# The last mixer's gate units ahead of its attention, its gate chains beside the attention, and its modulation units over four column strips

### Which function is being tuned?

```python
mod = silu(c) @ w_mod[layer] + b_mod[layer]        # six vectors of 1024, for c and for c_ctx
h, hc = modulate(rmsnorm_2(x, g), sh1, sc1), modulate(rmsnorm_2(ctx, g), csh1, csc1)
cq, ckv, kpe, hq, hi, hg, ff, fb = split(h @ w_in)     # and the same of hc
o_mla_lat = attend_blocks(q_lat, K, V)                 # 4 heads, 256 queries, 512 keys
for fr, lb_tab, rev in ((ff, lb_fwd, False), (fb, lb_bwd, True)):
    f = lb + (1 - lb) * sigmoid(fr)                    # gates; k = 1 - f, log_f = log(f)
    s_ctx, _ = scan_direction(q_hc, k_c, v_hc, log_f_c, 0, rev)
    _, o_l = scan_direction(q_hl, k_l, v_hl, log_f_l, s_ctx, rev)   # chunks of 64, exp(cumsum(log_f))
    o_h_lat += o_l
lat_out = concat([o_mla_lat, rmsnorm_2(o_h_lat, g_on) * silu(hg)]) @ w_out
x = x + gt1 * lat_out                                  # gt1, and sh2, sc2, gt2 later, are of mod
```

### What was edited?

The two units of the forward gates and the two of the backward gates move ahead of the attention, and the two units of the recurrence's values move behind it. Half of a query or output-gate unit follows each of the first eight attention items. Between the items DVE and ACT do the gate chains, in pieces, with work tiles of their own. A modulation unit in the last mixer becomes 32 products of 64 columns on four strips of 32 output rows, in place of eight products of 256 columns; the weights of these units are laid out for it. The SiLU of the conditioning vectors moves to the start of the mixer. The diff, cut to its core (removed lines of the DVE part are in the functions above):

```diff
+                def gates(d, i):
 
                     step()
                     b = wide(t.wide)
-                    taken(HV[:, :, 256 * i:256 * i + 256], PS[:, b:b + 2, :].rearrange("p a (c f) -> p (a c) f", c=2))
-                    if i == 0:
+                    for s in range(2):
+                        a = act.activation(GK[d][:, s, 2 * i:2 * i + 2, :], PS[:, b:b + 2, s * T:(s + 1) * T], ACT.Copy)
+                    a.then_inc(S["wide_taken"], 1)
+                    t.wide += 1
+
+                for i in range(2):
+                    if i == 1:
                         act.wait_ge(S["csum"], 2)
                         act.activation(RQ, PS[:, 1, 0:T], ACT.Sqrt, bias=vcol("eps", 0), scale=1.0 / 256)\
                             .then_inc(S["crms"], 1)
+                    gates(0, i)
 ...
+                act.wait_ge(S["wide_taken"], 4)
+                act.activation(GK[0], GK[0], ACT.Sigmoid).then_inc(S["sig_ready"], 1)
+                for i in range(2):
+                    gates(1, i)
+                act.wait_ge(S["wide_taken"], t.wide)
+                act.activation(GK[1], GK[1], ACT.Sigmoid).then_inc(S["sig_ready"], 1)
+                act.preload_act_table_set("natural_log_exp_and_others")
+                act.wait_ge(S["roped"], 2)
+                for d in range(2):
+                    act.wait_ge(S["f_ready"], d + 1)
+                    act.activation(GL[d], GK[d], ACT.Ln).then_inc(S["lf_ready"], 1)
 ...
+                def context_decay(d):
+                    act.wait_ge(S["scan_r"], d + 1)
+                    act.activation(RS[d], RS[d], ACT.Exp).then_inc(S["exp_r"], 1)
+
+                def decays(d):
+
+                    b, mid = CB[d], GL[d][:, 1]
+                    act.wait_ge(S["d1_ready"], d + 1)
+                    act.activation(KA[d], mid, ACT.Exp, scale=-1.0).then_inc(S["e1_ready"], 1)
+                    last = 0 if d else CH - 1
+                    act.activation(EL[d], b.rearrange("p h (c t) -> p h c t", c=4)[:, :, :, last], ACT.Exp)\
+                        .then_inc(S["e1_ready"], 1)
+                    act.wait_ge(S["e1_ready"], 4 * d + 2)
+                    act.activation(mid, mid, ACT.Exp).then_inc(S["e1_ready"], 1)
+                    act.activation(b, b, ACT.Exp).then_inc(S["e1_ready"], 1)
+                    act.activation(GL[d][:, 0], GL[d][:, 0], ACT.Exp, scale=-1.0).then_inc(S["e2_ready"], 1)
+
+                for i in range(8):
+                    if i == 2:
+                        context_decay(0)
+                    if i == 4:
+                        decays(0)
+                    if i == 7:
+                        context_decay(1)
+                    ahead(t.u)
+                    item(i)
+                    if i % 2:
+                        used(t.u)
+                        t.u += 1
+                        dst = HQ if i < 4 else HG
+                        taken(dst[:, i - 1 - 4 * (i // 4):i + 1 - 4 * (i // 4), :],
+                              PS[:, wide(t.wide), :].rearrange("p (a b) -> p a b", a=2))
+                ahead(t.u)
+                decays(1)
 ...
+                if n:
+                    dve.tensor_tensor(MODV[:, 16 * n:16 * n + 16, :], PS[:, bank, 0:32].rearrange("p (m r) -> p m r", r=2),
+                                      VEC[:, VC["b_mod"] + 16 * n:VC["b_mod"] + 16 * n + 16].unsqueeze(2)
+                                      .broadcast_to([P, 16, 2]), ALU.add).then_inc(S["mod_vec"], 1)
+                    return
 ...
+                def rates(d):
+                    dve.wait_ge(S["sig_ready"], d + 1)
+                    for h in range(4):
+                        g = GK[d][:, :, h, :]
+                        ins = dve.tensor_scalar(g, g, OML[:, d, h:h + 1], LBV[:, d, h:h + 1], ALU.mult, ALU.add)
+                    ins.then_inc(S["f_ready"], 1)
 ...
+                for i in range(2):
+                    ahead(t.u)
+                    t.u += 1
+                link(dve.memset(M64, 1.0))
+                link(dve.memset(M64.rearrange("p (a b) -> p a b", b=CH)[:, :, 0:1], 0.0))
+                rates(0)
+                rates(1)
 ...
+                def context_sums(d):
+
                     dve.wait_ge(S["lf_ready"], d + 1)
                     link(dve.tensor_scalar(GK[d], GK[d], -1.0, 1.0, ALU.mult, ALU.add))
                     for h in range(4):
                         for half in range(2):
                             lo = P * ((1 - half) if d == 0 else half)
                             first = lo + P - 1 if d == 0 else lo
                             before = first + 1 if d == 0 else first - 1
+                            init = RS[d][:, h, before:before + 1] if half else 0.0
+                            g, o = GL[d][:, 1, h, lo:lo + P], RS[d][:, h, lo:lo + P]
                             if d == 0:
                                 g, o = g[:, ::-1], o[:, ::-1]
                             link(dve.tensor_tensor_scan(o, ones, g, init, ALU.mult, ALU.add))
+                    dve.tensor_tensor(RS[d], RS[d], GL[d][:, 1], ALU.subtract).then_inc(S["scan_r"], 1)
+
+                def context_keys(d):
                     dve.wait_ge(S["exp_r"], d + 1)
+                    dve.tensor_tensor(GK[d][:, 1], GK[d][:, 1], RS[d], ALU.mult).then_inc(S["kw_ready"], 1)
                     dve.wait_ge(S["kw_ready"], d + 1)
 
+                def chunk_sums(d):
+                    b = CB[d].rearrange("p h (c t) -> p (h c) t", t=CH)
+                    for h in range(0, 4, 2):
+                        o, l = (v[:, h:h + 2, :].rearrange("p h t -> p (h t)") for v in (CB[d], GL[d][:, 0]))
+                        if d:
+                            o, l = o[:, ::-1], l[:, ::-1]
+                        ins = dve.tensor_tensor_scan(o, M64, l, 0.0, ALU.mult, ALU.add)
+                    link(ins)
                     mid, end = (CH // 2, 0) if d else (CH // 2 - 1, CH - 1)
+                    for tt, at in ((GL[d][:, 1], mid), (GL[d][:, 0], end)):
+                        ins = dve.tensor_tensor(tt.rearrange("p h (c t) -> p (h c) t", t=CH), b,
                                                 b[:, :, at:at + 1].broadcast_to([P, 16, CH]), ALU.subtract)
                         if at == mid:
                             link(ins)
                     ins.then_inc(S["d1_ready"], 1)
+
+                def queries(d):
                     dve.wait_ge(S["e1_ready"], 4 * d + 4)
+                    dve.wait_ge(S["wide_taken"], 13)
                     link(dve.tensor_tensor(QA[d], QA[d], HQ, ALU.mult))
                     link(dve.tensor_tensor(EQ[d], EQ[d], HQ, ALU.mult))
+
+                def keys(d):
+                    dve.wait_ge(S["e2_ready"], d + 1)
+                    link(dve.tensor_tensor(KA[d], KA[d], GK[d][:, 0], ALU.mult))
+                    dve.tensor_tensor(KD[d], KD[d], GK[d][:, 0], ALU.mult).then_inc(S["qk_ready"], 1)
                     dve.wait_ge(S["qk_ready"], d + 1)
+
+                for i in range(10):
+                    if i % 2 == 0 and i < 8:
+                        ahead(t.u)
+                        t.u += 1
+                    item(i)
+                    if i == 1:
+                        context_sums(0)
+                    if i == 2:
+                        context_keys(0)
+                    if i == 3:
+                        chunk_sums(0)
+                    if i == 4:
+                        queries(0)
+                    if i == 5:
+                        keys(0)
+                    if i == 6:
+                        context_sums(1)
+                    if i == 7:
+                        context_keys(1)
+                    if i == 8:
+                        ahead(t.u)
+                chunk_sums(1)
+                ahead(t.u)
+                t.u += 1
+                ahead(t.u)
+                t.u += 1
+                queries(1)
+                keys(1)
+                dve.wait_ge(S["op_hi"], t.op + 1)
+                for k in range(4):
+                    ins = dve.tensor_tensor(XL[:, k, 0:T], QN[:, k, :], XH[:, k, 0:T].bitcast(F32), ALU.subtract)
+                ins.then_inc(S["op_lo"], 1)
 
 ...
-            def modulation(g, bank):
+            def modulation(g, bank, strips=False):
 
                 pe.wait_ge(w_loaded[t.u % RING], 16 * (t.u // RING + 1))
                 for k in range(KT):
+                    for j in range(4 if strips else 0):
+                        c = k * 256 + 64 * j
+                        mm = pe.matmul(PS[32 * j:32 * j + 32, bank, 64 * g:64 * g + 64], SCP[:, k, :],
+                                       raw[:, t.u % RING, c:c + 64], start=(k == 0), stop=(k == KT - 1))
+                    if strips:
+                        continue
                     mm = pe.matmul(PS[32 * (g // 2):32 * (g // 2) + 32, bank, (g % 2) * 256:(g % 2) * 256 + 256],
                                    SCP[:, k, :], raw[:, t.u % RING, k * 256:(k + 1) * 256],
                                    start=(k == 0), stop=(k == KT - 1))
 ...
```

(119 more changed lines are left out.)

### What did one profiled run look like?

How to read it: one execution, slowest core, us unless ns; L and a number is a source line. 1 busy time by engine, 2 the same in 40 slices (tenths; PEclk the granted TensorE clock), 3 DMA queues, 4 the chain that set the end, 5 groups by cost and what they waited for, 6 DMA issues and landing times.

```text
span 1941.2 us, 35498 instructions
## 1 busy us (share of the span) xinstructions
PE 1803.3 (93%) x14787; PEld 1675.4 (86%) x14798; DVE 1216.6 (63%) x1511; ACT 868.2 (45%) x981; POOL 163.1 (8%) x130
## 2 busy tenths in 40 slices
PE   6999999989899977999999997999798999889997
PEld 6989999889899856999989887999675765879997
DVE  5447777867877688577775356777634336564544
ACT  4455555564454402555553455666433133034333
POOL 1001000108500422000010010000000000000000
PEclk9999999999999989999999898999999899899999
DMA  6404545435455324445445222545213126125552
GB/s 244 167 11 163 192 175 191 177 131 177 154 189 179 126 74 168 174 159 183 177 162 185 87 98 101 194 174 193 87 44 130 65 93 254 66 84 189 182 176 84
DMA packets 39618, 284.42 MB, mean 147 GB/s; under 512 B 4528, under 2 KB 4528, under 8 KB 5360
## 3 DMA queue, kind: packets, MB, share of 16 engines
q1 hardware_dynamic: 38880, 279.94, 40.1%
q10 hardware_dynamic: 656, 3.28, 0.4%
HBM read 282.15 MB, written 1.05 MB: 146 GB/s over the span
## 4 chain that ended last, share of the span: by engine, by line
PE 73%; DVE 14%; ACT 6%; issue 3%; POOL 2%; DMA 1%; POOLq 0%; DVEq 0%; ACTq 0%; SPq 0%
PE PS L1508 20%; PE PS L1510 19%; PE PS L1509 19%; DVE wlo L806 4%; ACT whi L344 3%; PE PS L1522 2%; DVE AR L945 2%; PE PS L1691 1%; PE PS L1599 1%; PE PS L1701 1%; POOL AR L2203 1%; ACT AR L436 1%; DMA raw<-wst 1%; PE PS L2046 1%; PE PS L2017 1%
## 5 line engine op out<-in xcount | busy, mean ns | idle before, releaser
L1508 PE MATMUL PS<-XH,whi 128*128 128x256 f32 (+2 forms) x2696 | 787.5, 292 | 44.2 <-DVE wlo L806 23.2
L1509 PE MATMUL PS<-XL,whi 128*128 128x256 f32 (+2 forms) x2696 | 778.9, 289 | 0.0
L1510 PE MATMUL PS<-XH,wlo 128*128 128x256 f32 (+2 forms) x2696 | 778.8, 289 | 0.0
L806 DVE TENSOR_TENSOR wlo<-raw,whi 128x2048 fp32r<-128x2048 f32 x240 | 558.7, 2331 | 230.5 <-ACT whi L344 230.3
L1508 PEld LDWEIGHTS PS<-XH,whi 128*128 128x128 f32 (+1 forms) x2696 | 523.4, 194 | 55.7 <-issue 34.2
L1509 PEld LDWEIGHTS PS<-XL,whi 128*128 128x128 f32 (+1 forms) x2696 | 523.7, 194 | 4.3 <-issue 0.2
L1510 PEld LDWEIGHTS PS<-XH,wlo 128*128 128x128 f32 (+1 forms) x2696 | 523.1, 194 | 4.2
L344 ACT ACTIVATE whi<-raw 128x2048 fp32r<-128x2048 f32 x240 | 456.1, 1902 | 83.8 <-PE PS L1510 52.5
L1508 PE MATMUL PS<-HH,whi 128*128 128x256 f32 x880 | 252.1, 287 | 13.1 <-DVE HL L965 8.5
L1509 PE MATMUL PS<-HL,whi 128*128 128x256 f32 x880 | 251.1, 285 | 0.0
L1510 PE MATMUL PS<-HH,wlo 128*128 128x256 f32 x880 | 251.0, 285 | 0.0
(11 more groups left out here) (330 smaller groups left out, 1751.1 us busy)
## 6 DMA issues: line engine op xcount, KB each, us to landing
raw<-wst SPq DMA_DIRECT2D x264, 1024.0 KB, 4.8
XT<-x_in SPq DMA_DIRECT2D x2, 512.0 KB, 5.9
AR<-sbc ACTq DMA_DIRECT2D x1, 1024.0 KB, 6.9
AR<-ctxin ACTq DMA_DIRECT2D x1, 1024.0 KB, 5.7
y_out<-XT SPq DMA_DIRECT2D x1, 1024.0 KB, 3.9
AR<-sgw ACTq DMA_DIRECT2D x1, 512.0 KB, 3.6
AR<-sgb ACTq DMA_DIRECT2D x1, 512.0 KB, 4.4
CST<-cst SPq DMA_DIRECT2D x1, 480.0 KB, 8.2
```

The source lines that it names most:

```text
L806: dve.tensor_tensor(wlo[:, r, :], raw[:, u % RING, :], whi[:, r, :].bitcast(F32), ALU.subtract)\
L1508: pe.matmul(dst, sh, mh, start=first, stop=False, **kw)
L1509: pe.matmul(dst, sh, ml, start=False, stop=False, **kw)
L1510: return pe.matmul(dst, sl, mh, start=False, stop=last, **kw)
```

### How long did it take before?

| what | value |
|---|---|
| median of three runs | 1943.76 us |
| the profiled execution, its own time | 1942.99 us |
| its span in the trace | 1941.2 us |
| PE busy | 1803.3 us (93%) |
| weight loads of PE busy | 1675.4 us (86%) |
| DVE busy | 1216.6 us (63%) |
| ACT busy | 868.2 us (45%) |
| HBM traffic over the span | 146 GB/s |
| modulation products of all 24 units (line 1522), PE busy | 83.7 us |

### What happened to the run time?

New time over old: 1.0084, so slower.

The changed kernel takes 1960.09 us (median of 4 runs: 1957.21, 1957.40, 1962.77 and 1962.78) against 1943.8 us: ratio 1.0084, 95% interval 1.0064 to 1.0104, so 16 us slower. The profiled execution took 1957.21 us, its span is 1955.4 us, 14.2 us more than the span before. Stages are therefore counted from that memset, within one trace.

The account below looks back on a forecast made before the run. Behind the attention, TensorE's sixteen modulation units were taken as the path, becoming bound by weight streaming. 17 us saved there, less 4 us (3 attention, 1 clock), gave 13 us net: 1930 us, with 8 in 10 between 1921 and 1939.

Parts of the forecast that it names:

- a net loss of about 3 us: Attention items: gate work moved between them was to cost about 3 us net, before 1 us more for a lower clock.
- VectorE's 25 us of added work: Attention items: about 25 of the 41.6 us of VectorE's work behind the attention would now lie between the items.
- the half unit after each item: Attention items: TensorE's half units should cover the softmax chain, which left TensorE idle before; no separate size given.
- The wait for the gates' logarithm: First attention items: they wait for the backward gates' logarithm, about 4 us.
- The rival named in the prediction: VectorE's in-order gate pieces hold each item, attention grows over 20 us, weights stay slow: about 1955 us; chance of slower 0.05.
- its other condition: Modulation, in the slower case: weights stream no faster than 308 GB/s, 3.4 us a unit.
- The modulation: Last mixer's sixteen units: TensorE waits for weights, last unit ends about 40 us after the start against 57; 17 us saved.
- the stream: Modulation: three units lie ready, thirteen must stream at 2.8 us each, 36 us.
- The clock: A lower clock while TensorE waits for weights costs 1 us.

### Why was the prediction wrong?

**The outcome and its main cause.** 1930 us was forecast, 13 us faster; the kernel came out 16 us slower, at 1960.09 us, outside the range of 1921 to 1939. The main cause is the attention stage: between the position rotations of queries and keys and the modulation the changed kernel takes 145.1 us against 115.4. In it TensorE waits 37.0 us for VectorE's scaled probabilities, against 11.0 before. Most of that comes from where the weight splits (a unit's high part by ScalarE, its low part by VectorE) stand in the in-order queues. ScalarE reached a unit's high part only behind the gate exponentials (at 1533.67 us for one unit), and VectorE had the low part ahead of the next item's maximum, so the item waited for both, though the unit was not yet needed. With the splits moved behind the items, and all gate pieces (the parts of the gate chains between the items) left where the change put them, the wait is 19.4 us and the kernel takes 1937.59 us: 22 us less, and faster than before the change.

**The step that failed: "a net loss of about 3 us" in the attention.** It measured 29.7 us, or 25.9 up to the modulation with the 3.8 us gained ahead of the stage. The prediction set VectorE's 25 us of added work against TensorE's free time and took the half unit after each item as cover. The 25 us were well sized (23.7 measured), but busy time was not the limit: VectorE was busy 52.5 of 99.1 us there. Nor did the half units cover the softmax chain: where nothing else held an item, TensorE still waited 1.6 us at it, as before the change, because VectorE takes the maximum of one item's scores ahead of scaling the probabilities of the one before, and TensorE's half unit stands behind both. Two things more were missed. First, a unit's second half now ends right ahead of an even item, and in the program the next split waits for that end, so that it could not run beside a unit as it had done; it stood between the unit and the item. With all gate pieces moved behind the attention TensorE waited 4.3 us at such an item, against 1.6 at an odd one. Second, a gate piece on VectorE, its exponentials on ScalarE, the split on both and the item's maximum form one chain across two in-order queues. At one item 10.7 us of TensorE's time went into it. The wait for the gates' logarithm, put at about 4 us, was not too small: TensorE waited 7.7 us at the first item, but 2.7 with the splits moved.

**The splits and the gate pieces share it.** Taking the splits away from the items gives 20.1 us of the stage back and taking the gate pieces out gives 13.1; both together give 29.1, with which the kernel takes 1929.38 us. So the splits are 16 to 20 us and the gate pieces 9 to 13, by which of them is taken away first. The rival named in the prediction, gate pieces that hold up each item (1955 us), had the direction and a part of the cause. That its time lies near the measured one is in part luck: it wanted over 20 us from the gate pieces, while with the splits behind the items the modulation starts 5.9 us later than before the change, counted from the start of the mixer, and its other condition, weights at no more than 308 GB/s, did not come about.

**The modulation: right in kind, too large in size.** It was forecast that TensorE would wait for weights, with the last unit some 40 us after the first in place of 57, and the chunks 17 us earlier. It took 45.4 us, the way on to the chunks 16.8 against 16.2, and the stretch gives 11 us. A unit on strips takes 0.97 us at full clock, near the 1.06 estimated; without the strips the modulation takes 54.4 us and the kernel 1965.96. The term that was mis-sized is the stream, thirteen units of 2.8 us or 36 us behind some 4 us to get going. The start took 4.2 us, but the thirteen units 41.3. The rate was not the reason: over these 41.3 us the weights came at 365 GB/s with a DMA share of 0.96, near the 375 estimated. (The whole modulation has 339 GB/s and 0.90, with the start in it.) What was left out, as far as the numbers tell, is that buffers that come free towards the end are loaded with the units behind the modulation: the weight queue moved 15.3 MB in the modulation, thirteen units are 13.6 MB, and the other 1.7 MB take 4.6 us at that rate, by estimate; no run tests it. The Trainium skill (DMA: Bandwidth & Descriptors, Specifications) gives a limit of about 358 GB/s of HBM bandwidth for one core. The traces do not agree: these 41.3 us ran at 365 GB/s, and the thirteen units of the kernel with the splits moved at 375.

**The clock: counted in one place of two.** One microsecond was set aside for a lower clock while TensorE waits for weights; the context-state products right behind the modulation took 1.4 us more than in the kernel without strips. Nothing was set aside for the attention. In its items the granted clock fell to 0.79, and the same instructions kept TensorE busy 61.2 us against 56.1 at 0.93, with splits and gate pieces both moved.

The Trainium skill (PSUM — Partial Sum Buffer, Engine vs sequencer instructions) calls the queues of ScalarE and VectorE strict FIFO; the traces agree, as VectorE sat idle for 6.02 us ahead of a split that was not yet needed, with the item's maximum behind it.

### What carries over to other kernels?

When work moves between the steps of a latency-bound loop, follow each in-order queue through one step and ask of every instruction ahead of the loop's own what it waits for; summed busy time does not show it. Prefetch work, such as splitting a unit two ahead of its use, belongs behind the instruction that another engine is waiting for: here that order alone is worth 22 us of 1960. And a faster consumer of streamed weights is worth only the distance to the stream's rate: a unit fell from 3.2 to about 1 us, and the sixteen from 54.4 to 45.4.

### What did the runs show of the hardware that was not expected?

The granted clock followed TensorE's idle time: over the same attention items it was 0.79, 0.84, 0.87 and 0.93 in kernels that waited 37.0, 25.2, 19.4 and 13.0 us. So 24 us less waiting went with 5 us less of busy time for the same instructions (61.2 to 56.1 us), on top of the wait itself.

On strips the modulation ran at a granted clock of 0.77, a mean over its two levels, against 1.00 without them in the same kernel. A unit that had waited for its weights took 1.10 us at the higher level (1.00) and up to 1.94 at the lower (0.50), both shorter than the 3.2 us from one streamed unit to the next (41.3 us for thirteen). But the context-state products right behind it took 5.18 us in place of 3.78.
